# A hybrid decoder layer on eight cores: a new order at the start, LayerNorm rows by products, and a ring of 17 slots

## The chip, the cores and the metric

The kernel runs on the eight cores of one Trainium2 chip. The metric is the device time of the slowest core, in microseconds (us). The cores do not exchange data: each works out 64 of the 512 tokens, and what it needs of the tokens before them it computes again.

## What is computed

One layer of a decoder, with x of 512 tokens x 2048 channels (`D_MODEL`), all float32. Cut to what matters:

```python
proj = x @ w_in
q, k, v, g_attn, x_rnn, g_rnn, m_attn, m_rnn = jnp.split(proj, SPLIT_POINTS, axis=-1)
attn = sliding_window_attention(q, k, v, sinks, rel_bias)        # 16 heads of 64, 4 kv heads, window 128
y_attn = (attn * jax.nn.silu(g_attn)) @ w_attn_out
h = rg_lru(causal_depthwise_conv(x_rnn, conv_w, conv_b), w_r, b_r, w_i, b_i, lru_lambda)
y_rnn = (h * jax.nn.silu(g_rnn)) @ w_rnn_out
mixed = jax.nn.sigmoid(m_attn) * y_attn + jax.nn.sigmoid(m_rnn) * y_rnn
out = mixed @ w_out
return layer_norm(DEEPNORM_ALPHA * x + out, ln_g, ln_b)
```

`rg_lru` has, per channel block of 128, two gates r and i = sigmoid(block product + bias), a = exp(-8 r softplus(-lambda)), u = sqrt(1 - a^2) i x, and the scan h[s] = a[s] h[s-1] + u[s] over all 512 positions.

## The kernel before

**Work.** Every core needs the recurrence over all positions up to its own, so it computes the RG-LRU branch for 512 positions (16 channel blocks t of 128 channels), keys and values for 192 positions, and everything else for its own 64 tokens. The recurrence and the keys before its own tokens run as three products with operands split into a high and a low part of type fp32r (hi x hi, hi x lo, lo x hi: `recurrence_part`, L903 to L905, and `previous_keys`, L912 to L914). ScalarE makes the high parts (L410 to L436), VectorE the low parts (L592 to L614). For the own tokens the weights stay float32: an "own unit" is 512 KB of weights, 128 rows x 1024 columns, taken by two products of 64 x 512 columns on the two halves of the array's columns (`own_unit`, L940). There are 208 of them, in groups: q, ga (attention gate), gr (recurrence gate, two halves), ma, at, mr (merge gates and attention output, two halves each), rn (recurrence output, into the bank misc) and out.

**Stages.** The list `STEPS` gives the order on each engine: ("A", 0..7), the eight units of x with the recurrence products of blocks 0 and 1; ("K", 0..7), eight units of key and value weights; then blocks t = 2..15 with four steps each, (t, 0) and (t, 2) the two halves of the recurrence products, (t, 1) and (t, 3) batches of own units, with the gate products of block t-1 (L951 to L953) after (t, 0); and the tail ("T", 0..7) with the last rn units and the out units. `BATCH` says which own units each batch takes: `AMONG_KEYS` gives 3, 3, 2, 2 units to the batches after keys 1, 3, 5 and 7, the rest is spread evenly by `SHARES` over the blocks 2 to 14, and (15, 3) takes five of the `HELD` rn units.

**Transfers.** SyncE (SP) issues all units of 512 KB in the order `STREAM` (L371) into a ring `raw` of `RING` = 16 slots, and waits for each slot's last user (`slot_free`). xt, the split x of 64 KB per partition, is last used by block 15; its place is then `raw_more`, 16 further slots, of which eight come free with each half of block 15. The first three units are issued in six pieces (L358, L361): x's two halves of 256 KB, and the first weights of blocks 0 and 1 in pieces of 128 and 384 KB. GpSimd (POOL) issues the rows of the attention bias, and at L401, after the attention, four broadcasts of the LayerNorm rows to 64 partitions each, 256 KB, into `ln_gb`.

**The recurrence of a block.** `convolution_begin` (ScalarE, L444) and three taps (VectorE, L622), the gate products on PE, `gate_sigmoids` (L463, L464), `decays` (L472 the squared decay by Exp, L475 Tanh, L476 Exp), `gate_input` (L636), `norm_square` (L641), `norm_root` (L480), and `recurrence` (L647 to L660: the reset at the core's start, a product, the scan at L653, and the own columns of h into h_own at L660). rec and drive have `NR` = 2 buffers, so the sigmoids of block t wait for the scan of block t-2.

**Groups.** The groups use the two halves of `own_bank` in turn; the first unit of a group waits until the group before last has been read (`bank_turn`, `read_of`). Unit 0 of at 1 so waits for the sigmoid of ma 1 (ScalarE, L494), which stands behind the gate sigmoids in ScalarE's order.

**Around it.** Before the first data arrives, seven products of 64 x 64 x 256 on zeros (L1006, L1007) run on PE. The LayerNorm at the end mixes the two halves of the partitions with two constant matrices of `half_constants`, which come with `lasting`, 260 KB, issued ahead of x unit 6.

Of the kernel before, what the change touches and what calls it, by code (L numbers as in the profile page):

```python
# [12 lines left out]
P = 128  # L13
# [13 lines left out]
SPAN = 256  # L27
# [6 lines left out]
RING = 16  # L34
# [17 lines left out]
BEFORE += [(("rn", p), k) for p in range(2) for k in range(HK)]  # L52
HELD = [(("rn", p), k) for p in range(2) for k in range(HK, KT - 2)]
# [5 lines left out]
AMONG_KEYS = 3, 3, 2, 2  # L59
BATCHES = [("K", j) for j in range(1, XU, 2)] + [(t, j) for t in range(2, KT - 1) for j in (1, 3)]  # L60
BATCH = {b: [BEFORE.pop(0) for _ in range(n)] for b, n in zip(BATCHES, AMONG_KEYS)}
SHARES = [-(-len(BEFORE) * i // (len(BATCHES) - XU // 2)) for i in range(len(BATCHES) - XU // 2 + 1)]
BATCH |= {b: BEFORE[first:last] for b, first, last in zip(BATCHES[XU // 2:], SHARES, SHARES[1:])}
# [3 lines left out]

ATT = 3

ITEMS, STREAM = [], []  # L70
for step in STEPS:
    c, j = step
    if c == "A":
        STREAM.append(("x", j, 0))
        if j in (0, XU // 2 - 1):
            STREAM += [("wx", t, int(j > 0)) for t in range(2)]
        ITEMS.append(("first", j, 0))
    elif c == "K":
        STREAM.append(("kv", j, 0))
        if j == XU // 2:  # L80
            STREAM.append(("wx", 2, 0))
        ITEMS.append(("keys", j, 0))
        if step in BATCHES:
            STREAM += [("own", g, k) for g, k in BATCH[step]]
            ITEMS += [("own", g, k) for g, k in BATCH[step]]
    elif c == "T":
        STREAM += [("own", g, k) for g, k in TAIL[j]]
        ITEMS += [("own", g, k) for g, k in TAIL[j]]
    elif j in (1, 3):
        STREAM += [("own", g, k) for g, k in BATCH[step]]  # L90
        ITEMS += [("own", g, k) for g, k in BATCH[step]]
    else:

        if (c, j) != (KT - 1, 2):
            STREAM.append(("wx", c, 1) if j == 0 else ("wx", c + 1, 0))
        ITEMS.append(("rec", c, j // 2))
# [20 lines left out]
def wx_number(t, h):  # L117


    return t + 5 if t < 2 else 2 * t + h + 3  # L120
# [7 lines left out]
def free_after(item):  # L128

    kind, a, b = item  # L130
    if kind == "x":
        return DONE["first", a, 0] - 0.5
    if kind == "kv":
        return DONE["keys", a, 0]
    if kind == "wx" and a < 2:
        return DONE["first", (XU // 2 - 1) * b, 0] - 0.4
# [8 lines left out]
free += [(DONE["rec", KT - 1, k // HK], RING + k, ("rec", KT - 1, k // HK)) for k in range(KT)]  # L145
# [16 lines left out]
def hybrid_layer(nc, x_units, kv_units, wx_units, own_units, gate_units, lasting, passing, one_hot,  # L162
                 ln, out):
    with ExitStack() as ctx:
# [28 lines left out]
        NR = 2  # L193
# [19 lines left out]
        ident = lasting_sb[:, 0:3 * P].rearrange("p (a n) -> p a n", a=3)  # L213
        chan_sb = lasting_sb[:, 3 * P:3 * P + 8 * KT].rearrange("p (t n) -> p t n", n=8)
        keep_sb = lasting_sb[:, 3 * P + 8 * KT:LASTING]
        scales = sb("scales", [P, 3, KT])
# [22 lines left out]
        sig_mr = sb("sig_mr", [P, 2, CHUNK])  # L239

        q_tok = g_rnn[:, 0, :]
        g_attn = g_rnn[:, 0, :]
        warm = g_rnn_t[:, :, :].rearrange("p k n -> p (k n)")
        WARM_UP = 7
# [15 lines left out]
        kv_used = sem("kv_used")  # L260
        bank_read = [sem("bank_read0"), sem("bank_read1")]
        zeros_ready = sem("zeros_ready")
        first_landed = [sem(f"first_landed{i}") for i in range(6)]
# [29 lines left out]
        last_landed = sem("last_landed")  # L293
        x_scaled = sem("x_scaled")
# [12 lines left out]
        def landed_count(item):  # L307

            return 16 * (TURN[AT[item]] - (SLOT[AT[item]] in SLOT[:3]))
# [6 lines left out]
        def split_of(t):  # L316

            return (kv_hi, kv_lo) if t == 1 else (wx_hi, wx_lo)

# [8 lines left out]
        def _(sp_eng):  # L328
            def slot_free(s):
# [5 lines left out]
                if kind == "x":  # L335
                    sp_eng.wait_ge(x_lo_ready, x_number(UK * a + 1))
                elif kind == "wx":
                    sp_eng.wait_ge(wx_lo_ready, wx_number(a, b))
                elif kind == "kv":
                    sp_eng.wait_ge(items_done, DONE["keys", a, 0])  # L340
                else:
                    sp_eng.wait_ge(items_done, DONE[before])

            for s, item in enumerate(STREAM):
                kind, a, b = item
                if kind == "x":
                    src = x_units[a]
                elif kind == "kv":
# [5 lines left out]
                if s == 0:  # L354

                    for piece in range(2):
                        cols = slice(S * piece, S * piece + S)
                        sp_eng.dma_start(raw_of(("x", 0, 0))[:, cols], x_units[0][:, cols]).then_inc(first_landed[piece], 16)  # L358
                        cols = slice(0, UK * P) if piece == 0 else slice(UK * P, UNIT)
                        for t in range(2):  # L360
                            sp_eng.dma_start(raw_of(("wx", t, 0))[:, cols], wx_units[2 * t][:, cols]  # L361
                                             ).then_inc(first_landed[2 + 2 * piece + t], 16)
                if s < 3:
                    continue
                if item == ("x", 6, 0):
                    sp_eng.dma_start(lasting_sb[:, :], lasting).then_inc(lasting_landed, 16)
# [17 lines left out]
        def _(pool):  # L384
# [13 lines left out]
            pool.wait_ge(attn_saved, 2)  # L398
            for n in range(2):
                for half in range(2):  # L400
                    pool.dma_start(ln_gb[OWN * half:OWN * half + OWN, n, :, :].rearrange("p a n -> p (a n)"),  # L401
                                   ln[n, half].partition_broadcast(OWN)).then_inc(last_landed, 16)

        @block.scalar
        def _(act):
            A = nc.scalar.activation

            def x_high_first(k):
                act.wait_ge(first_landed[k], 16)
                A(xt[:, k, 0, :], raw_of(("x", 0, 0))[:, S * k:S * k + S], ACT.Copy).then_inc(x_hi_ready, 1)  # L410

            def wx_high_first(piece, t):
                act.wait_ge(first_landed[2 + 2 * piece + t], 16)
                cols = slice(0, UK * P) if piece == 0 else slice(UK * P, UNIT)
                A(split_of(t)[0][:, 0, cols], raw_of(("wx", t, 0))[:, cols], ACT.Copy).then_inc(wx_hi_ready, 1)
# [31 lines left out]
            def gate_high(t):  # L447
                act.wait_ge(gate_landed[t % 2], 16 * (t // 2 + 1))
                if t >= 1:
                    act.wait_ge(gates_done, t)  # L450
                A(gate_hi[:, :], gate_raw[:, t % 2, :], ACT.Copy).then_inc(gate_hi_ready, 1)

            def convolved_high(t):
                act.wait_ge(conv_tap, 3 * t + 3)
                if t >= 1:
                    act.wait_ge(gates_done, t)
                A(xc_hi[:, :], xc[:, t % 2, :], ACT.Copy).then_inc(xc_hi_ready, 1)

            def gate_sigmoids(t):
                act.wait_ge(gates_done, t + 1)  # L460
                if t >= NR:
                    act.wait_ge(scan_done, t - NR + 1)
                A(rec[:, t % NR, :], gate_bank[:, 0, :], ACT.Sigmoid, bias=chan_sb[:, t, 5:6]).then_inc(sig_r_ready, 1)  # L463
                A(drive[:, t % NR, :], gate_bank[:, 1, :], ACT.Sigmoid, bias=chan_sb[:, t, 6:7]).then_inc(sig_i_ready, 1)  # L464

            def decays(t):
                act.wait_ge(sig_r_ready, t + 1)
                if t == 0:
                    act.wait_ge(scales_ready, 3)
                else:  # L470
                    act.wait_ge(norm_sq_ready, t)
                A(decay_sq[:, :], rec[:, t % NR, :], ACT.Exp, scale=scales[:, 2, t:t + 1]).then_inc(decay_sq_ready, 1)  # L472
                if t >= 1:
# [15 lines left out]
            def group_sigmoid(g):  # L489
# [5 lines left out]
                elif kind == "mr":  # L495
                    act.wait_ge(attn_saved, 2)
# [12 lines left out]
            for step in STEPS:  # L509
                c, j = step  # L510
                if c == "A":
                    if j == 0:
                        for piece in range(2):
                            x_high_first(piece)
                            wx_high_first(piece, 0)
                            wx_high_first(piece, 1)
                    else:
                        x_high(j)
                    if j == XU // 2 - 1:
# [65 lines left out]
        def _(dve):  # L585
            V = nc.vector

            def x_low_first(k):
                dve.wait_ge(x_hi_ready, k + 1)
                whole = raw_of(("x", 0, 0))[:, S * k:S * k + S]  # L590
                V.tensor_copy(x_own[:, k, :], whole[:, S - OWN:S])
                V.tensor_tensor(xt[:, k, 1, :], whole, xt[:, k, 0, :], ALU.subtract).then_inc(x_lo_ready, 1)  # L592

            def wx_low_first(piece, t):
                dve.wait_ge(wx_hi_ready, 2 * piece + t + 1)
                cols = slice(0, UK * P) if piece == 0 else slice(UK * P, UNIT)
                hi, lo = split_of(t)
                V.tensor_tensor(lo[:, 0, cols], raw_of(("wx", t, 0))[:, cols], hi[:, 0, cols], ALU.subtract).then_inc(wx_lo_ready, 1)
# [12 lines left out]
            def wx_low(t, h):  # L611
                dve.wait_ge(wx_hi_ready, wx_number(t, h))
# [25 lines left out]
            def norm_square(t):  # L638
                dve.wait_ge(decay_sq_ready, t + 1)
                dve.wait_ge(tanh_ready, t + 1)  # L640
# [3 lines left out]
            def recurrence(t):  # L644
                dve.wait_ge(decay_ready, t + 1)
# [31 lines left out]
            def softplus_end():  # L677
# [11 lines left out]
                for n, factor in enumerate((-LRU_C, LRU_C, -2.0 * LRU_C)):  # L689
# [70 lines left out]

            def sum_stats(p):
# [3 lines left out]
            V.memset(warm, 0.0).then_inc(zeros_ready, 1)  # L765
            for step in STEPS:
                c, j = step
                if c == "A":
                    if j == 0:
                        for piece in range(2):  # L770
                            x_low_first(piece)
                            wx_low_first(piece, 0)
                            wx_low_first(piece, 1)
                    else:
                        x_low(j)
                    if j == XU // 2 - 1:
# [42 lines left out]
                elif j == 2 and c != "T":  # L819
                    if c + 1 < KT:  # L820
# [59 lines left out]
            dve.wait_ge(last_landed, 64)  # L880
# [12 lines left out]
        def _(pe):  # L893
# [12 lines left out]

            def previous_keys(u):
# [17 lines left out]
            def residual(p):  # L925


                for k in (HK * p, HK * p + 4, HK * p + 1, HK * p + 5, HK * p + 2, HK * p + 6, HK * p + 3, HK * p + 7):
                    n, b = k % HK // 4, k % 4
                    mm(own_bank[OWN * n:OWN * n + OWN, bank_turn(("out", p))[0], b * P:b * P + P], x_own[:, k, :], ident[:, 0, :],  # L930
# [276 lines left out]
```

## Time and profile before

| what | value |
|---|---|
| runs shown (3) | 447.75 to 471.67 us, median 448.99 |
| profiled execution | 448.3 us |
| its span, core 1, the slowest | 446.5 us (the other cores 443.7 to 445.6) |
| PE busy | 429.2 us, 96% |
| ScalarE, VectorE busy | 210.9 us, 47%; 195.1 us, 44% |
| moved | 139.73 MB, mean 313 GB/s |

The rows are of the profiled execution on core 1; times in them count from the span's start. An engine is busy while an instruction of it runs; the idle time ahead of an instruction is put down to what ended it. The DMA share is the mean busy share of the core's 16 DMA engines. A float32 product leaves two records, an fp32r product one.

### The profile page before, as it was taken

The numbers are of one execution on the slowest core, as the hardware profiler recorded it, in microseconds if no ns is written. First come the engines' busy times: TensorE is split into PE (matmuls) and PEld (weight loads), VectorE is DVE, ScalarE is ACT, GpSimd is POOL, SyncE is SP. The second block draws the span as 40 slices with busy tenths as digits, with TensorE's granted clock in tenths as the row PEclk, the third lists the DMA queues.
The fourth block names the chain that finished last, engine by engine and source line by source line (L and its number), as shares of the span: only waits on it lengthen the run. The fifth ranks groups of instructions, "written<-read, shape, count | busy, mean of one in ns | idle before, by whom it ended". The sixth has DMA issues, their size and how long they took to land.

```text
span 446.5 us, 5029 instructions; the slowest of 8 cores (443.7 to 446.5 us)
## 1 busy us (share of the span) xinstructions
PE 429.2 (96%) x1920; PEld 241.3 (54%) x1920; DVE 195.1 (44%) x300; ACT 210.9 (47%) x277; POOL 7.2 (2%) x17
## 2 busy tenths in 40 slices
PE   8899999999999999999999999999999999998983
PEld 4674546565555555565656555655555555643321
DVE  3656644546726351534444342625252525443003
ACT  4534159644655554635364544455455555671000
POOL 0000030000000001000000000000000000000000
PEclk9999999999999999999999999999999999999997
DMA  7999999999999999999999999999999999999991
GB/s 225 314 322 342 326 294 307 330 345 335 318 320 348 336 310 300 342 327 343 338 305 322 325 328 295 309 306 321 313 316 304 310 331 317 338 344 327 326 305 54
DMA packets 41043, 139.73 MB, mean 313 GB/s; under 512 B 4683, under 2 KB 7276, under 8 KB 41020
## 3 DMA queue, kind: packets, MB, share of 16 engines
q1 hardware_dynamic: 40220, 137.27, 94.6%
q0 software_dynamic: 800, 2.15, 1.9%
q8 instruction: 15, 0.25, 0.3%
q14 instruction: 8, 0.07, 0.0%
HBM read 138.56 MB, written 0.84 MB: 312 GB/s over the span
## 4 chain that ended last, share of the span: by engine, by line
PE 80%; DMA 12%; DVE 3%; ACT 2%; SPq 2%; issue 1%; DVEq 0%
PE own_bank L940 30%; PE xr_bank L903 13%; PE xr_bank L904 11%; PE xr_bank L905 11%; PE misc L940 5%; DMA raw<-kv_units 4%; DMA raw<-own_units 4%; DMA raw<-x_units 3%; PE gate_bank L951 2%; PE gate_bank L953 2%; PE gate_bank L952 2%; SPq L371 1%; PE own_bank L921 1%; PE misc L980 1%; DVE kv_lo L609 1%
## 5 line engine op out<-in xcount | busy, mean ns | idle before, releaser
L940 PE MATMUL own_bank<-raw,x_own 128*64 128x512 f32 x512 | 115.4, 596 | 0.0
L903 PE MATMUL xr_bank<-xt,wx_hi 128*128 128x512 f32 x240 | 97.6, 407 | 2.3 <-DVE xt L604 2.3
L904 PE MATMUL xr_bank<-xt,wx_hi 128*128 128x512 f32 x240 | 94.2, 392 | 0.0
L905 PE MATMUL xr_bank<-xt,wx_lo 128*128 128x512 f32 x240 | 93.8, 391 | 0.0
L940 PEld LDWEIGHTS own_bank<-raw,x_own 128*64 128x64 f32 x512 | 34.8, 137 | 67.0 <-issue 66.6
L903 PEld LDWEIGHTS xr_bank<-xt,wx_hi 128*128 128x128 f32 x240 | 45.2, 188 | 33.6 <-issue 21.3
L622 DVE SCALAR_TENSOR_TENSOR xc<-xr_bank,lasting_sb,xc 128x511 f32<-128x511 f32 (+2 forms) x48 | 35.9, 748 | 46.2 <-ACT xc L444 45.0
L614 DVE TENSOR_TENSOR wx_lo<-raw,wx_hi 128x1024 fp32r<-128x1024 f32 x29 | 35.4, 1222 | 46.0 <-ACT wx_hi L436 45.9
L905 PEld LDWEIGHTS xr_bank<-xt,wx_lo 128*128 128x128 f32 x240 | 45.2, 188 | 10.0
L904 PEld LDWEIGHTS xr_bank<-xt,wx_hi 128*128 128x128 f32 x240 | 45.3, 189 | 8.5
L463 ACT ACTIVATE rec<-gate_bank,lasting_sb 128x512 f32<-128x512 f32 x16 | 11.0, 688 | 81.2 <-PE gate_bank L953 81.2
L636 DVE TENSOR_TENSOR drive<-drive,xc 128x512 f32<-128x512 f32 x16 | 11.1, 693 | 72.3 <-ACT drive L464 72.3
L444 ACT ACTIVATE xc<-xr_bank,lasting_sb 128x512 f32<-128x512 f32 x16 | 12.4, 774 | 61.9 <-PE xr_bank L905 61.9
L436 ACT ACTIVATE wx_hi<-raw 128x1024 fp32r<-128x1024 f32 x29 | 30.2, 1043 | 1.8 <-DMA raw<-wx_units 1.8
L940 PE MATMUL misc<-raw,h_own 128*64 128x512 f32 x128 | 28.9, 596 | 1.8 <-DVE h_own L660 1.8
L463 ACT ACT_TABLE_LOAD x16 | 20.5, 1283 | 0.3
L472 ACT ACT_TABLE_LOAD x16 | 20.5, 1283 | 0.3
L480 ACT ACT_TABLE_LOAD x16 | 20.5, 1283 | 0.3
L653 DVE TENSOR_TENSOR_SCAN norm<-rec,drive 128x512 f32<-128x512 f32 x16 | 19.6, 1225 | 1.7
L940 PEld LDWEIGHTS misc<-raw,h_own 128*64 128x64 f32 x128 | 8.7, 137 | 18.8 <-issue 16.1
L428 ACT ACTIVATE kv_hi<-raw 128x1024 fp32r<-128x1024 f32 x8 | 8.4, 1055 | 19.0 <-DMA raw<-kv_units 13.9
L940 PE MATMUL own_bank<-raw,mixed_t 128*64 128x512 f32 x64 | 15.0, 598 | 2.2 <-DMA raw<-own_units 2.0
(148 smaller groups left out, 411.3 us busy)
## 6 DMA issues: line engine op xcount, KB each, us to landing
raw<-own_units SPq DMA_DIRECT2D x192, 512.0 KB, 13.1
raw<-wx_units SPq DMA_DIRECT2D x30, 512.0 KB, 12.6
raw_more<-own_units SPq DMA_DIRECT2D x16, 512.0 KB, 15.0
raw<-kv_units SPq DMA_DIRECT2D x8, 512.0 KB, 17.7
raw<-x_units SPq DMA_DIRECT2D x7, 512.0 KB, 13.8
gate_raw<-gate_units SPq DMA_DIRECT2D x16, 128.0 KB, 15.4
ln_gb<-ln POOLq DMA_DIRECT2D x4, 256.0 KB, 10.4
raw<-wx_units SPq DMA_DIRECT2D x2, 384.0 KB, 6.9
```

The source lines that it names most:

```text
L436: A(split_of(t)[0][:, h, :], raw_of(("wx", t, h)), ACT.Copy).then_inc(wx_hi_ready, 1)
L444: A(xc[:, t % 2, :], xr_bank[:, t % 2, :], ACT.Identity, scale=chan_sb[:, t, 3:4], bias=chan_sb[:, t, 4:5]).then_inc(conv_begun, 1)
L463: A(rec[:, t % NR, :], gate_bank[:, 0, :], ACT.Sigmoid, bias=chan_sb[:, t, 5:6]).then_inc(sig_r_ready, 1)
L472: A(decay_sq[:, :], rec[:, t % NR, :], ACT.Exp, scale=scales[:, 2, t:t + 1]).then_inc(decay_sq_ready, 1)
L480: A(norm[:, :], norm[:, :], ACT.Sqrt).then_inc(norm_ready, 1)
L614: V.tensor_tensor(lo[:, h, :], raw_of(("wx", t, h)), hi[:, h, :], ALU.subtract).then_inc(wx_lo_ready, 1)
L622: V.scalar_tensor_tensor(xc[:, t % 2, back:S], xr_bank[:, t % 2, 0:S - back], chan_sb[:, t, 3 - back:4 - back], xc[:, t % 2, back:S], ALU. ...
L653: V.tensor_tensor_scan(norm[:, :], rec[:, t % NR, :], drive[:, t % NR, :], 0.0, ALU.mult, ALU.add).then_inc(scan_done, 1)
L903: mm(bank, hi, xt[:, k, 0, :], start=(k == 0), stop=False)
L904: mm(bank, hi, xt[:, k, 1, :], start=False, stop=False)
L905: return mm(bank, lo, xt[:, k, 0, :], start=False, stop=(k == KT - 1))
L940: ins = mm(bank[rows], tokens[:, k, :], weights[:, CHUNK * n:CHUNK * n + CHUNK], start=(k == 0 and kind != "out"), stop=(k == last))
```

## The change

1. The first three units are put together anew on the host: `first` 0 and 1 hold one k tile of x and the weights for k tiles 0 and 1, or 2 and 3, of block 0 and 1, `first` 2 the weights for k tiles 4 to 7. Each is one transfer of 512 KB. VectorE makes the high parts of block 0's first weights, and `recurrence_first` takes lo x hi ahead of hi x lo for k = 0.
2. The warm-up is five products of 128 x 128 x 256 on ones; the memset writes 256 columns instead of 1024.
3. Ten own units of q: 2, 2 after the x units 5 and 7 (two stages earlier than before), then 2, 2, 1, 1 among the keys, instead of 3, 3, 2, 2 among the keys.
4. Two rn units (half 1, k = 6 and 7) move from the batches of the blocks to `TAIL` 1, which has seven units instead of five. The batches 2 to 14 are shared out anew.
5. The ring has 17 slots; the slots in xt's place come free tile by tile (`prefix_used`).
6. rec and drive have one buffer each. The squared decay is a product on VectorE after the decay. The gate products signal each half.
7. The LayerNorm rows come as four transfers of one row (4 KB). In (9, 1) and (9, 3) `spread_rows` spreads them over 64 partitions by eight products of one row of ones with one row of 512 columns into misc; ScalarE copies misc to ln_gb.
8. The halved constants are worked out by VectorE at (8, 2); `lasting` has 132 KB.

The core of the diff:

```diff
-RING = 16
+RING = 17
-BEFORE += [(("rn", p), k) for p in range(2) for k in range(HK)]
-HELD = [(("rn", p), k) for p in range(2) for k in range(HK, KT - 2)]
+BEFORE += [(("rn", p), k) for p in range(2) for k in range(HK - 2 * p)]
+HELD = [(("rn", p), k) for p in range(2) for k in range(HK - 2 * p, KT - 2)]
-AMONG_KEYS = 3, 3, 2, 2
-BATCHES = [("K", j) for j in range(1, XU, 2)] + [(t, j) for t in range(2, KT - 1) for j in (1, 3)]
+AMONG_FIRST = 2, 2, 2, 2, 1, 1
+BATCHES = [("A", j) for j in (5, 7)] + [("K", j) for j in range(1, XU, 2)] + [(t, j) for t in range(2, KT - 1) for j in (1, 3)]
...
     if c == "A":
-        STREAM.append(("x", j, 0))
-        if j in (0, XU // 2 - 1):
-            STREAM += [("wx", t, int(j > 0)) for t in range(2)]
+        STREAM += [("first", 0, 0), ("first", 1, 0)] if j == 0 else [("x", j, 0)]
+        if j == 1:
+            STREAM.append(("first", 2, 0))
+        if j == XU // 2 - 1:
+            STREAM += [("wx", t, 1) for t in range(2)]
         ITEMS.append(("first", j, 0))
+        if step in BATCHES:
+            STREAM += [("own", g, k) for g, k in BATCH[step]]
+            ITEMS += [("own", g, k) for g, k in BATCH[step]]
...
-free += [(DONE["rec", KT - 1, k // HK], RING + k, ("rec", KT - 1, k // HK)) for k in range(KT)]
+free += [(DONE["rec", KT - 1, k // HK] - (HK - 1 - k % HK) / HK, RING + k, ("prefix", k, 0)) for k in range(KT)]
...
-        NR = 2
+        NR = 1
...
-        WARM_UP = 7
+        warm = sig_ma[:, 0, 0:SPAN]
+        WARM_UP = 5
...
             pool.wait_ge(attn_saved, 2)
+            pool.memset(ones[:, :], 1.0).then_inc(ones_ready, 1)
             for n in range(2):
-                for half in range(2):
-                    pool.dma_start(ln_gb[OWN * half:OWN * half + OWN, n, :, :].rearrange("p a n -> p (a n)"),
-                                   ln[n, half].partition_broadcast(OWN)).then_inc(last_landed, 16)
+                for p in range(2):
+                    pool.dma_start(ln_rows[n][OWN * p:OWN * p + 1, :, :].rearrange("p a n -> p (a n)"), ln[n, p:p + 1, :]
+                                   ).then_inc(ln_landed, 16)
...
-                A(decay_sq[:, :], rec[:, t % NR, :], ACT.Exp, scale=scales[:, 2, t:t + 1]).then_inc(decay_sq_ready, 1)
...
             def norm_square(t):
+                dve.wait_ge(decay_ready, t + 1)
+                V.tensor_tensor(decay_sq[:, :], rec[:, t % NR, :], rec[:, t % NR, :], ALU.mult).then_inc(decay_sq_ready, 1)
+                dve.wait_ge(tanh_ready, t + 1)
...
+                if c == LN and j in (2, 3):
+                    act.wait_ge(ln_spread, j - 1)
+                    A(ln_gb[:, j - 2, :, :], misc[:, :, :], ACT.Copy).then_inc(ln_saved, 1)
...
+            def spread_rows(n):
+                if n == 0:
+                    pe.wait_ge(ones_ready, 1)
+                    pe.wait_ge(ln_landed, 64)
+                    pe.wait_ge(gr_saved, 2)
+                else:
+                    pe.wait_ge(ln_saved, 1)
+                for half in range(2):
+                    rows = slice(OWN * half, OWN * half + OWN)
+                    for p in range(2):
+                        row = slice(OWN * p, OWN * p + 1)
+                        ins = mm(misc[rows, p, :], ones[row, :], ln_rows[n][row, half, :], start=True, stop=True)
+                ins.then_inc(ln_spread, 1)
...
                     if k == 0 and kind == "rn":
-                        pe.wait_ge(gr_saved, 2)
+                        pe.wait_ge(ln_saved, 2)
```

## Rows read from the trace of the kernel before

**Rows 1.** Windows: start:end, length, busy of PE, PEld, DVE, ACT, POOL, PEclk, DMA share, GB/s.

```profile
1.90:8.00 6.10, 6.01 (x14) 3.01 (x14) 1.38 (x5) 1.52 (x4) 0.00 (x0) 1.00 0.78 199
8.00:20.00 12.00, 9.88 (x35) 7.31 (x35) 7.94 (x12) 6.93 (x8) 0.00 (x0) 1.00 1.00 339
...
160.00:185.00 25.00, 25.00 (x119) 14.56 (x118) 10.55 (x16) 13.06 (x18) 2.08 (x4) 1.00 1.01 307
185.00:290.00 105.00, 104.17 (x458) 59.81 (x454) 46.23 (x68) 51.71 (x65) 0.00 (x0) 1.00 0.99 324
290.00:375.60 85.60, 85.60 (x375) 47.62 (x375) 33.63 (x49) 45.35 (x58) 0.00 (x0) 1.00 0.99 313
375.60:437.70 62.10, 58.23 (x286) 25.77 (x284) 17.05 (x26) 17.84 (x23) 0.00 (x0) 1.00 0.95 318
437.70:446.50 8.80, 1.69 (x8) 0.75 (x8) 4.19 (x10) 0.20 (x1) 0.00 (x0) 0.69 0.16 60
```

**Rows 2.** Waits of PE: what waited, for whom: us in total, times, longest.

```profile
PE xr_bank L903 <- DVE xt L604: 2.3, 3, 1.3
PE own_bank L940 <- DMA raw<-own_units: 2.0, 4, 1.4
...
PE misc L940 <- DVE h_own L660: 1.8, 1, 1.8
PE misc L912 <- DVE kv_lo L609: 1.1, 1, 1.1
...
PE own_bank L940 <- ACT sig_ma L494: 0.8, 1, 0.8
```

**Rows 3.** The chain that ended last: start, us, what.

```profile
97.82 1.45 PE misc L980 x16
99.27 5.30 PE own_bank L940 x24
...
418.37 19.32 DMA raw<-own_units
```

**Rows 4.** Transfers of own units issued in 60:100, 200:250, 290:330, 330:375 (last: us to landing).

```profile
raw<-own_units SPq DMA_DIRECT2D x19, 512.0 KB, 18.4
...
raw<-own_units SPq DMA_DIRECT2D x26, 512.0 KB, 10.9
...
raw<-own_units SPq DMA_DIRECT2D x22, 512.0 KB, 7.5
...
raw<-own_units SPq DMA_DIRECT2D x25, 512.0 KB, 8.5
```

**Rows 5.** Transfers issued from 0 to 375.6 us.

```profile
raw<-own_units SPq DMA_DIRECT2D x175, 512.0 KB, 12.5
...
ln_gb<-ln POOLq DMA_DIRECT2D x4, 256.0 KB, 10.4
...
lasting_sb<-lasting SPq DMA_DIRECT2D x1, 260.0 KB, 15.6
```

**Rows 6.** Timeline of the start: start, us, instruction [idle before, what ended it].

```profile
3.42 0.63 ACT L410 ACTIVATE xt<-raw 128x512 fp32r<-128x512 f32 x1 [1.40 <-DMA raw<-x_units]
...
7.00 0.42 ACT L415 ACTIVATE wx_hi<-raw 128x256 fp32r<-128x256 f32 x1 [2.95 <-DMA raw<-wx_units]
...
8.15 0.79 PE L903 MATMUL xr_bank<-xt,wx_hi 128*128 128x512 f32 x1
```

**Rows 7.** The second key unit: its issue, its us to landing, its split, its first product.

```profile
16.57 0.68 SPq L371 DMA_DIRECT2D raw<-kv_units  x1
...
raw<-kv_units SPq DMA_DIRECT2D x1, 512.0 KB, 17.5
...
34.80 1.06 ACT L428 ACTIVATE kv_hi<-raw 128x1024 fp32r<-128x1024 f32 x1 [5.14 <-PE xr_bank L905]
...
37.17 0.50 PE L912 MATMUL misc<-kv_hi,xt 128*128 128x512 f32 x1 [1.11 <-DVE kv_lo L609]
```

**Rows 8.** The costliest groups of the page: the gate sigmoid and the gate input.

```profile
L463 ACT ACTIVATE rec<-gate_bank,lasting_sb 128x512 f32<-128x512 f32 x16 | 11.0, 688 | 81.2 <-PE gate_bank L953 81.2
L636 DVE TENSOR_TENSOR drive<-drive,xc 128x512 f32<-128x512 f32 x16 | 11.1, 693 | 72.3 <-ACT drive L464 72.3
```

More of the change, by code:

```diff
@@ L135, in free_after @@
     if kind == "wx" and a < 2:
[L136 removed]
+        return DONE["first", XU // 2 - 1, 0] - 0.4
     if kind == "wx":
@@ L340, in slot_free @@
                     sp_eng.wait_ge(items_done, DONE["keys", a, 0])
+                elif kind == "prefix":
+                    if a % HK < HK - 1:
+                        sp_eng.wait_ge(prefix_used, a - a // HK + 1)
+                    else:
+                        sp_eng.wait_ge(items_done, DONE["rec", KT - 1, a // HK])
                 else:
@@ L406, in _, with first_high @@
             A = nc.scalar.activation
[L408 to L415, printed above, removed]
+            def first_high(u):
+                item = ("first", u, 0)
+                act.wait_ge(landed_sem(item), landed_count(item))
+                if u < 2:
+                    A(xt[:, u, 0, :], raw_of(item)[:, 0:S], ACT.Copy).then_inc(x_hi_ready, 1)
+                for t in (1,) if u < 2 else (0, 1):
+                    hi, lo, whole = first_weights(u, t)
+                    A(hi, whole, ACT.Copy).then_inc(wx_hi_ready, 1)
             def x_high(u):
@@ L512, in _ @@
                     if j == 0:
[L513 to L516, printed above, removed]
+                        first_high(0)
+                        first_high(1)
                     else:
                         x_high(j)
+                    if j == 1:
+                        first_high(2)
                     if j == XU // 2 - 1:
@@ L769, in _ @@
                     if j == 0:
[L770 to L773, printed above, removed]
+                        first_low(0)
+                        first_low(1)
                     else:
                         x_low(j)
+                    if j == 1:
+                        first_low(2)
                     if j == XU // 2 - 1:
@@ L905, in recurrence_part, with recurrence_first @@
                 return mm(bank, lo, xt[:, k, 0, :], start=False, stop=(k == KT - 1))
+            def recurrence_first(t):
+                hi, lo = (part[:, 0, 0:P] for part in split_of(t))
+                bank = xr_bank[:, t % 2, :]
+                if t == 0:
+                    pe.wait_ge(first_hi_ready, 1)
+                    pe.wait_ge(x_hi_ready, 1)
+                else:
+                    pe.wait_ge(wx_hi_ready, 1)
+                mm(bank, hi, xt[:, 0, 0, :], start=True, stop=False)
+                pe.wait_ge(wx_lo_ready, t + 1)
+                mm(bank, lo, xt[:, 0, 0, :], start=False, stop=False)
+                if t == 0:
+                    pe.wait_ge(x_lo_ready, 1)
+                mm(bank, hi, xt[:, 0, 1, :], start=False, stop=False)
             def previous_keys(u):
```

173 lines of the change are left out of this document (103 added, 70 removed).

## The prediction, made before the change was timed

> **What bounds it now.** I read the windows of the trace first, then TensorE's waits, then the chain that ended last, then the transfers. TensorE (PE) is busy 25.00 of 25.00, 104.17 of 105.00 and 85.60 of 85.60 us in three stretches between 160 and 375.6 us [rows 1], and its waits in the whole execution that the table lists come to single microseconds [rows 2]. Yet the DMA share is about 1.00 from 8 to 375.6 us too [rows 1], so the reader has to ask which of the two waits for the other. The time from issue to landing answers. It is 18.4 us between 60 and 100 us, falls to 10.9 and 7.5, and is 8.5 from 330 to 375 us [rows 4]: the queue in front of the DMA engines has shrunk to about five units of 512 KB, because a transfer may only start when PE gives a slot of the ring back. At 375.6 us, 175 own units have been issued [rows 5], and the plan in the code uses 160 ahead of block 15: the ring is full. So PE sets the pace up to there. From 375.6 us on the sides change: xt becomes 16 more slots, everything left is issued, the last unit takes 19.32 us from its issue and lands at 437.7 [rows 3], and PE waits for own units four times, 2.0 us together, all at the end [rows 2]. That stretch moves 318 GB/s x 62.1 us = 19.7 MB, 37.7 units, 1.65 us each [rows 1]. After it 8.80 us are left [rows 1], which no edit touches but the wait for the LN rows, long fulfilled.
>
> The sum is made against this execution: 448.3 us, of which the span is 446.5, so 1.8 lie around it. It stands 0.7 under the median of the runs, 448.99.
>
> **Two prices.** 24 records of own units take 5.30 us [rows 3]. A float32 product of 512 columns leaves two records, an own unit is two products, so this is six units: 0.88 us a unit, 0.44 a product.
>
> **The start.** Between 1.9 and 8 us the DMA moves 199 GB/s, then 339 [rows 1]: 6.1 x (1 - 199/339) = 2.5 us are lost, and the first weights are split at 7.00 and used at 8.15 [rows 6]. Six issues become three, with the same bytes. What the low rate comes from no row says; the gain g lies between 0 (the rate stays, whatever the pieces) and 2.5 (all of it came from the small ones). Only the first pair of weight pieces is as small as 128 KB, so I stay under the middle: g = 1.
>
> The four own units put ahead of the first key unit take 4 x 0.524 MB at 339 GB/s = 6.2 us of DMA, but give PE 4 x 0.88 = 3.5 us of work. The second key unit landed at 16.57 + 17.5 = 34.1 [rows 7]. It would land at 34.1 + 6.2 - g - 0.4 (0.128 MB of constants no longer loaded ahead of it) = 38.9. The split before TensorE's use takes 37.17 - 34.80, 2.4 [rows 7], so PE could go on at 41.3. Before, PE went on at 37.17, and with four more units done it would have been 40.7. So this costs 0.6. Bounds: with g = 0 it costs 1.6; from the other side, if nothing of it is late and the waits for xt (2.3) and kv_lo (1.1) go [rows 2], 3.4 are gained. The row of the 17.5 us queue is the nearest: **-0.6**. The denser warm-up can bring the faster products earlier, but the first ones wait for data, so I count it inside these bounds.
>
> **The wait for sig_ma** (0.8, [rows 2]) stands in block 10, where the second half of the `at` units starts too early after the sigmoid; the new shares put one more unit of 0.88 in front of it: **+0.8** (0 if the sigmoid is later, 0.8 at most).
>
> **The LN rows.** Four transfers of 256 KB go [rows 5], in which the stretch 160 to 185 fell to 307 GB/s [rows 1]; eight products of one row, 64 columns by 512, come into block 9. None like it is in the trace. In pairs, as the own units run, they take 8 x 0.44 = 3.5 us. The score products of 64x64 take 1.45 us for 16 records of 192 columns [rows 3], or 3.9 us for 512 columns: nearly the same. One at a time it is 7.0, four at once 1.8. I take **-3.5**, by both rows. Two copies by ScalarE, a memset and the four small transfers lie in gaps: ScalarE waits 81.2 us over 16 blocks ahead of the gate sigmoids alone [rows 8], 5 us a block. The second row product waits for the first copy, with a half block of recurrence products between them. The Trainium skill, "TensorE: Matmul & The Clock Gate", Part 3: Packing small matmuls, has products on different row and column tiles of the array run concurrently; by that rule four would share a slot, and the sum would come out 1.7 us lower. The score products, on two tiles, agree only as far as pairs.
>
> **At no cost.** One rec and drive buffer: the gate sigmoids wait for the scan of the block before, and behind them in ScalarE's queue stand the group sigmoid and the decays, for which PE would wait at the next gates. The 5 us of idle time cover it; gone, each block would pay the missing part. The squared decay on VectorE costs 693 ns [rows 8] behind the same cover, VectorE being under half busy in every long stretch of [rows 1]. The halves of the identity are worked out at block 8, long before the last products. SP gets 14 more waits at the freed prefix, each at its place in the issue order. The sigmoid of mr and the first rn unit wait for LN copies that are some blocks old by then.
>
> **Moved units, ring, prefix.** Two rn units go from ahead of block 15 to behind it: PE gets there 2 x 0.88 = 1.8 earlier, but two units more are left to land, and a 17th slot takes one back. The bytes saved, 1.05 - 0.02 + 0.13 MB at 0.318 MB/us [rows 1, 5] = 3.7 us, are worth up to three units that have landed by then (with g), none if the queue is at its floor. It is 7.5 and then 8.5 [rows 4], so at no hard floor at the end: I take two. The prefix comes free tile by tile, up to a half block earlier; over that half block, 5.5 us, the rate can rise from 313 to 318 or 339 [rows 1]: 0.1 to 0.5, I take 0.4. The wait for h_own, 1.8 [rows 2], is filled by the two units, but lies under the transfers.
>
> **Sum.** PE: -0.6 + 0.8 - 3.5 = -3.3, with +1.8 for the moved units: block 15 begins 1.5 us later. Left to land: +2 - 1 - 2 = -1 unit, -1.65; prefix -0.4. The last landing moves by +1.5 - 1.65 - 0.4 = -0.55: span 446.0, time 447.8. As a second reading, PE's own path behind block 15 is +1.5 + 1.8 - 1.8 - 2.0 (waits for own units) = -0.5. Both end together, so neither can come much lower without the other.
>
> **Rivals.**
> - *The start pays in full*: +3.4 in place of -0.6. PE is 4.0 earlier, and the transfers, by the bytes alone, 2.5 + 3.7 = 6.2; PE is the later: 443.8. For it: the low rate of the first 6 us; against: the row of 17.5 us, under which the key units wait.
> - *Four row products at once*: 1.7 less: 446.1. For it: their four tiles differ; against: two of four share columns.
> - *Row products one at a time* (the other side): 3.5 more in block 9, 451.3. It decides from 4.0 us on: above this the change is slower than before. For it: operands of one row have no row in the trace; against: the score products.
> - *The new start does nothing* (g = 0): 1.0 more, 448.8, no change. For it: x's first half was in use at 3.42, the first weights, issued right behind, only at 7.00 [rows 6]; if the way from issue to landing is long in itself, the new form pays it too.
>
> **Chances.** The forecast 0.45 (own range 445.3 to 450.3), start in full 0.17, four at once 0.13, one at a time 0.12, nothing at the start 0.13. The range takes in 443.8 and 451.3 with about a microsecond at either end: 442.5 to 452.5. A measurement of this kernel can tell about 2%, 9 us, from no change; only several bounds together reach that: faster 0.04, slower 0.03, the rest 0.93.
>
> **What will show it.** The first real product well ahead of 8.15 (start); the wait ahead of the second key unit, over 1.1 (key units late); no wait for sig_ma; eight products in block 9 within 3 to 4 us; the last own unit landing half a microsecond earlier, and still a wait for own units in the tail. A landing time that does not move although PE enters block 15 later would make the forecast wrong: then the DMA, not PE, had set the pace all along. So would a new wait for a gate sigmoid or a scan.

## The result and the profile after

The changed kernel is slower: the ratio of its time to that of the kernel before, measured beside it, is 1.0056, 95% interval 1.0042 to 1.007, that is +2.5 us. (In ten of the 21 executions of either kernel, and in all of two experiments below, some cores have a lower granted clock, 0.81 over a long stretch where a trace shows it, and the time is 20 us or more longer: ratios and comparisons of cores leave these out, and the medians of all 21 runs, 452.09 and 450.61 us, mix both kinds.) Forecast were 447.8 us, half a microsecond faster than the profiled execution of before, 448.3; by the ratio it is 450.8, within the stated 442.5 to 452.5, but a loss where a gain was forecast. The profiled execution of the changed kernel takes 451.84 us, its span is 450.0 us on core 5; the spans of the eight cores have a median of 447.5, against 444.2 before.

The windows of core 5, columns as in [rows 1]. The start moves 261 GB/s where it moved 199, and in the long middle PE no longer has the 0.83 us of idle time that it had from 185 to 290 us:

```profile
1.90:8.00 6.10, 6.03 (x16) 4.05 (x14) 2.05 (x6) 1.35 (x4) 0.00 (x0) 1.00 0.90 261
...
185.00:290.00 105.00, 105.00 (x471) 59.91 (x470) 49.84 (x77) 52.27 (x64) 0.00 (x0) 1.00 0.99 307
```

The waits of PE on the same core, as [rows 2]. The waits for the sigmoid sig_ma and for kv_lo are gone and that for h_own is 0.7 where it was 1.8. A new one stands second among the waits for another engine's result: 2.0 us for `g_rnn`, on every core, at line 1019, where PE transposes q in block 2 and waits for VectorE to have copied q out of its bank:

```profile
PE own_bank L1002 <- DMA raw<-own_units: 3.4, 7, 1.0
PE xr_bank L949 <- DVE xt L636: 2.7, 3, 1.1
PE misc L1019 <- DVE g_rnn L899: 2.0, 1, 2.0
...
PE misc L1002 <- DVE h_own L693: 0.7, 1, 0.7
```

The timeline of core 5 around that wait tells how it comes about. The gate sigmoids of block 1, with their table load, now stand behind the scan of block 0 (`NR` = 1). All of ScalarE's work after them is later in relation to that scan, the split of the next weights with it, and VectorE, which takes its work in order, reaches the copy of q only at 84.03. PE had come to it at 82.7:

```profile
73.53 1.23 DVE L686 TENSOR_TENSOR_SCAN norm<-rec,drive 128x512 f32<-128x512 f32 x1
...
74.83 1.28 ACT L487 ACT_TABLE_LOAD   x1 [2.13 <-DVE norm L686]
76.13 0.69 ACT L487 ACTIVATE rec<-gate_bank,lasting_sb 128x512 f32<-128x512 f32 x1
...
82.17 0.69 DVE L672 TENSOR_TENSOR decay_sq<-rec 128x512 f32<-128x512 f32 x1
...
84.03 0.68 DVE L899 COPY g_rnn<-own_bank 128x512 f32<-128x512 f32 x1
...
84.77 0.66 PE L1019 MATMUL misc<-lasting_sb,g_rnn 128*128 128x128 f32 x4 [2.03 <-DVE g_rnn L899]
```

In the kernel before (core 1) the load ran ahead of the scan and the sigmoid beside it, and the copy ended at 84.22, before PE came:

```profile
74.52 1.28 ACT L463 ACT_TABLE_LOAD   x1
75.33 1.23 DVE L653 TENSOR_TENSOR_SCAN norm<-rec,drive 128x512 f32<-128x512 f32 x1
75.82 0.69 ACT L463 ACTIVATE rec<-gate_bank,lasting_sb 128x512 f32<-128x512 f32 x1
...
83.54 0.68 DVE L853 COPY g_rnn<-own_bank 128x512 f32<-128x512 f32 x1
...
84.85 0.60 PE L958 MATMUL misc<-lasting_sb,g_rnn 128*128 128x128 f32 x4
```

The wait has a sequel. Two windows of 86.0 to 88.6 us, first core 5, then core 1 (the granted clock stands third from the end): core 5 runs at 0.50, the lower level of 1.2 GHz, core 1 at 1.00, though both had waited 2.0 us:

```profile
86.00:88.60 2.60, 2.60 (x9) 0.73 (x7) 2.20 (x6) 1.29 (x2) 0.00 (x0) 0.50 1.05 369
...
86.00:88.60 2.60, 2.60 (x16) 1.00 (x16) 2.23 (x4) 1.42 (x4) 0.00 (x0) 1.00 0.95 303
```

To see where the time went on all cores, I took the start of each half block of recurrence products from the timelines of both profiled executions, subtracted, and took out 0.87 us for each own unit that stands ahead of it in one kernel and not in the other:

| PE's arrival at | shift, median of 8 cores (least to most) | what lies ahead of it |
|---|---|---|
| block 2, second half | -1.2 (-2.0 to +0.7) | the start, keys, first units |
| block 3 | +2.3 (+0.9 to +4.7) | the copy of q |
| block 9 | +2.3 | nothing new |
| block 9, second half | +3.3 | four row products |
| block 10 | +4.3 | four row products |
| block 10, second half | +3.2 | no wait for sig_ma |
| block 15 | +3.2 (+1.8 to +5.5) | nothing new |

Between the first two rows three cores lose 2.2 us and five lose 3.9: the wait alone, or the wait and the clock. With two units fewer ahead of it, block 15 begins 1.5 us later as it stands, and from there to the end the median core takes 72.6 us in place of 71.0. The two parts, 1.5 and 1.6 us, make up nearly all of the 3.3 us by which the median span grew.

The transfers of own units in the four stretches of [rows 4], now on core 5. The time to landing falls to 8.2 us already by 200 to 250 us; from there on it does not get shorter:

```profile
raw<-own_units SPq DMA_DIRECT2D x19, 512.0 KB, 18.2
...
raw<-own_units SPq DMA_DIRECT2D x25, 512.0 KB, 8.2
...
raw<-own_units SPq DMA_DIRECT2D x21, 512.0 KB, 10.2
...
raw<-own_units SPq DMA_DIRECT2D x25, 512.0 KB, 11.2
```

The last own unit of that core, in the chain that ended last, lands at 441.2, where on core 1 of the kernel before it was 437.7 [rows 3]:

```profile
422.94 18.25 DMA raw_more<-own_units
```

### The profile page after: what moved, and what is told of

It is laid out like the page before. It is cut to its first block, busy times and chain, and to the rows that moved or that the text cites. A ratio compares the mean times of both kernels' runs of the same rounds, so it can differ in the third digit from the quotient of the medians.

```text
span 450.0 us, 5065 instructions; the slowest of 8 cores (446.2 to 450.0 us)
## 1 busy us (share of the span) xinstructions
PE 431.7 (96%) x1932; PEld 241.3 (54%) x1932; DVE 206.9 (46%) x324; ACT 203.6 (45%) x263; POOL 7.2 (2%) x18
## 4 chain that ended last, share of the span: by engine, by line
PE 81%; DMA 7%; DVE 4%; ACT 4%; issue 1%; SPq 1%; DVEq 0%; ACTq 0%
PE own_bank L1002 31%; PE xr_bank L949 13%; PE xr_bank L950 11%; PE xr_bank L951 11%; DMA raw_more<-own_units 4%; PE misc L1002 4%; DMA raw<-x_units 3%; PE own_bank L983 2%; PE gate_bank L1014 1%; PE gate_bank L1013 1%; PE gate_bank L1015 1%; PE misc L974 1%; SPq L393 1%; ACT L498 1%; DVE norm L686 1%
## 5 line engine op out<-in xcount | busy, mean ns | idle before, releaser
L1002 PE MATMUL own_bank<-raw,x_own 128*64 128x512 f32 x512 | 117.5, 604 | 0.0
L668 DVE TENSOR_TENSOR drive<-drive,xc 128x512 f32<-128x512 f32 x16 | 11.1, 692 | 70.8 <-ACT drive L489 70.8
L1002 PE MATMUL misc<-raw,h_own 128*64 128x512 f32 x120 | 27.0, 596 | 0.7 <-DVE h_own L693 0.7
L1002 PE MATMUL own_bank<-raw,mixed_t 128*64 128x512 f32 x68 | 16.5, 600 | 3.4 <-DMA raw<-own_units 3.4
```

The lines of the kernel that those rows point to most:

```text
L1002: ins = mm(bank[rows], tokens[:, k, :], weights[:, CHUNK * n:CHUNK * n + CHUNK], start=(k == 0 and kind != "out"), stop=(k == last))
```

## The experiments

The theory was: PE sets the pace up to block 15, so the new wait and the clock behind it, and the row products, arrive there in full; what lies behind block 15 is set by the number of units left to land, and bytes saved earlier change nothing there. The rivals were that the bytes alone set the end, and, for the wait, that the square on VectorE or the earlier start makes it and not the single buffer.

**The wait taken away.** `e1_q_copy_first`: the changed kernel, with the copy of q at the head of its step.

```diff
                 elif j == 2 and c != "T":
+                    if READ_AT["q", 0] == step:
+                        dve.wait_ge(items_done, DONE["own", ("q", 0), KT - 1])
+                        V.tensor_copy(q_tok, own_bank[:, bank_turn(("q", 0))[0], :]).then_inc(bank_read[...], 1)
                     if c == KT // 2:
...
-                    if READ_AT.get(g) == step and g[0] == "q":
...
```

> The changed kernel with one edit: VectorE copies q out of its bank at the head of step (2, 2) and no longer behind the recurrence work of that step. Theory: the 2.0 us wait of TensorE for this copy in block 2, and the stretch at half clock that some cores show right behind it, are carried to the end by TensorE. The wait is gone, no stretch of block 2 below full clock, block 15 begins 2.2 to 3.5 us earlier on every core, the time is about 3.3 us under that of the changed kernel, so 0.8 us under the kernel before (ratio 0.998). Rival, the transfers set the end by their bytes alone: block 15 begins earlier, the last landing does not move, ratio 1.0056 as for the changed kernel.

Measured: ratio 0.9978 (0.9954 to 1.0002). The wait for `g_rnn` is in no core's list, and no core is below full clock from 80 to 100 us. Block 3 begins 1.0 us earlier than before, where the changed kernel began it 2.3 later; the last landing comes some 2 to 6 us sooner. So the whole loss of the change hung on this one copy; whether a gain of 1.0 us is left is not clear of the noise. That the bytes alone set the end is out.

**What makes the wait.** `e7_square_by_exp` puts the square back on ScalarE. `e10_before_one_buffer` and `e11_before_one_buffer_dve_square` take the kernel before and put in one buffer, and one buffer with the square on VectorE. `e2_ring16_two_buffers` is the changed kernel with two buffers and 16 slots; `e2_ring16`, with 16 slots and one buffer, is beside it.

```diff
# e10: the kernel before
-        NR = 2
+        NR = 1
...
         drive = sb("drive", [P, NR, S])
+        sb("place_of_second_buffers", [P, 2, S])
# e2_ring16_two_buffers: the changed kernel (e2_ring16: the first edit alone)
-RING = 17
+RING = 16
...
-        NR = 1
+        NR = 2
```

> The changed kernel with the squared decay by Exp on ScalarE again, as before; rec and drive keep one buffer each. Theory: the single buffer makes the wait of block 2, since the gate sigmoids with their table load stand behind the scan of block 0; the square moves 0.7 us from VectorE's side of the chain to ScalarE's, so the wait stays at about 2 us and the time is that of the changed kernel, ratio 1.0056. Rival, the square on VectorE is the cause: wait 1.3 us or less, time 0.7 to 2 us less, ratio 1.001 to 1.004.

> The kernel before with one buffer each for rec and drive, and nothing else (the places of the second ones stay empty). Theory: the sigmoids of block 1 wait for the scan of block 0 and come some 2.1 us later (scan over at 76.6, table load of 1.28 us, against 75.8 in the kernel before); the copy of q was 0.6 us ahead of TensorE, so TensorE waits about 1.5 us in block 2: ratio 1.003, up to 1.006 where half clock follows. Rival, the wait needs the other parts of the change (the earlier start, the square): no wait, ratio 1.000.

> The kernel before with one buffer each for rec and drive and the squared decay as a product on VectorE. Theory: as with one buffer alone, a wait of 1.3 to 1.7 us in block 2, ratio 1.003 to 1.006. Rival, the square adds its 0.69 us: wait 2.2 us, ratio 1.005 to 1.008.

> The changed kernel with a ring of 16 slots. Theory: what is left to land when TensorE enters block 15 sets the tail, so one slot less is one unit more, 1.65 us: about 4.1 us over the kernel before (ratio 1.009), last landing 1.65 us later than with 17. Rival, the bytes alone set the end: the same time as with 17 slots, ratio 1.0056, last landing unmoved.

> The changed kernel with 16 slots and two buffers each for rec and drive, as before. Theory: the gate sigmoids of block 1 no longer wait for the scan of block 0, the copy of q comes 0.7 us earlier, and the wait in block 2 is 1.3 us in place of 2.0; the other 0.7 are the square on VectorE and the earlier arrival of TensorE. Time 0.7 us under the run with 16 slots and one buffer. Rival, the square alone is late: wait 2.0 us as in the changed kernel and no gain; rival, the single buffer alone: no wait at all and 2 to 3 us less.

Measured: with the square by Exp 1.0062 (1.0018 to 1.0105), and of the six cores at full clock five wait 2.0 to 2.2 us and one 0.8: the square is not what counts. The two kernels with one buffer put into the kernel before came out at 1.058 and 1.056. This is the price of the granted clock of 0.81, which four cores of the profiled execution have in a long stretch from about 90 us on, as this window of core 0 of the first shows:

```profile
96.00:100.00 4.00, 4.00 (x17) 3.03 (x17) 0.00 (x0) 0.07 (x1) 0.00 (x0) 0.81 1.01 360
```

Their cores at full clock show the wait itself. Core 2 of the kernel before with one buffer, waits of PE:

```profile
PE misc L941 <- DVE h_own L661: 2.8, 1, 2.8
...
PE misc L959 <- DVE g_rnn L854: 1.4, 1, 1.4
```

It is 1.4 on all four of them (1.5 expected), 1.2 with the square on VectorE, and from block 2 to block 3 PE loses 1.6 and 1.4 us. So the single buffer alone makes the wait. The rest up to 2.0 fits PE's reaching block 2 1.2 us earlier in the changed kernel; no run separates it. The wait for h_own in the tail grows too, to 2.8 from 1.8, by the same buffer.

The ring of 16 alone: 1.0113 (1.0046 to 1.018), within the expected direction, but its interval touches that of the changed kernel, and its start came out 0.7 us worse, so it doesn't price the slot. The same ring with two buffers: 1.0004 (0.9976 to 1.0032), with no wait for `g_rnn` at all. That is the rival of the single buffer alone: I had expected 1.3 us to be left. Its timeline on core 1 shows why; the load and the sigmoid no longer stand behind the scan:

```profile
72.71 1.28 ACT L487 ACT_TABLE_LOAD   x1
...
73.52 1.23 DVE L686 TENSOR_TENSOR_SCAN norm<-rec,drive 128x512 f32<-128x512 f32 x1
74.00 0.69 ACT L487 ACTIVATE rec<-gate_bank,lasting_sb 128x512 f32<-128x512 f32 x1
```

Beside the first run, which has 17 slots and no wait either, its tail (from block 15 to the end, median of the cores) is 73.8 us against 72.3: by this pair a slot is worth 1.5 us, close to the 1.65 that the forecast gave it. The pair with the wait doesn't show it: `e2_ring16` has 72.8 against the changed kernel's 72.6, with block 15 beginning 0.8 later.

**The wait put in.** `e12_before_q_copy_late`: the kernel before with three memsets on VectorE ahead of the copy; they came out at 0.91 us each, 3.3 us from the first to the end of the last.

```diff
                         dve.wait_ge(items_done, DONE["own", g, KT - 1])
+                        for n in range(3):
+                            V.memset(sig_ma[:, :, :], 0.0).then_inc(filled, 1)
+                            dve.wait_ge(filled, n + 1)
```

> The kernel before with three memsets of 1024 columns on VectorE ahead of the copy of q, some 2.7 us; they touch a place that is not in use then. Theory: the copy comes 2.1 us late for TensorE, which waits that long in block 2, some cores run at half clock for 2 to 4 us behind it, block 15 begins 2.1 to 3.6 us later and the time is 2.1 to 3.5 us more, ratio 1.005 to 1.008. Rival, the tail has room for it (the transfers set the end): ratio 1.000 to 1.001.

Measured: 1.0107 (1.0066 to 1.0148), above the expected ratio, as is the wait: 2.8 to 2.9 us in place of 2.1. From block 2 to block 3 PE loses 3.1 us where the clock stays up (core 6) and 4.7 where it falls (cores 0, 1 and 7), and block 15 begins 3.4 to 4.9 us later. So a wait at this place reaches the end, and the half clock adds 1.6 us on top. The tail has no room for it.

**The bytes.** `e3_no_ln_bytes`: the kernel before without the broadcasts; LayerNorm's scale and shift are left out, so its time is that of 1.05 MB less.

```diff
-            for n in range(2):
-                for half in range(2):
-                    pool.dma_start(ln_gb[...], ln[n, half].partition_broadcast(OWN)).then_inc(last_landed, 16)
+            pool.memset(ln_gb[:, 0, :, :], 1.0).then_inc(last_landed, 32)
+            pool.memset(ln_gb[:, 1, :, :], 0.0).then_inc(last_landed, 32)
```

> The kernel before without its four broadcasts of the LayerNorm rows: GpSimd fills their place with ones and zeros, so LayerNorm's scale and shift are left out of the computation; VectorE's work is the same. 1.05 MB less are moved, nothing else. Theory: the queue is at its floor long before block 15, so bytes saved at 175 us have no effect on the end: 0 to -0.5 us (ratio 0.999 to 1.000), own units landing sooner between 190 and 290 us and at the same time from block 15 on. The forecast's credit of two units: -3.3 us for 1.05 MB at 0.318 MB/us, bounded by TensorE's waits in the tail to about -2.0 us (ratio 0.9955).

Measured: 1.0017 (0.9984 to 1.005). The bytes bring nothing that can be measured; the credit of 0.9955 lies outside the interval. The landings of own units on core 1 in the stretches of [rows 4] show where it goes:

```profile
raw<-own_units SPq DMA_DIRECT2D x18, 512.0 KB, 18.2
...
raw<-own_units SPq DMA_DIRECT2D x26, 512.0 KB, 7.9
...
raw<-own_units SPq DMA_DIRECT2D x22, 512.0 KB, 7.1
...
raw<-own_units SPq DMA_DIRECT2D x25, 512.0 KB, 7.6
```

7.9 between 200 and 250 us in place of 10.9, and then 7.1 and 7.6 in place of 7.5 and 8.5: the queue is at its floor 50 us sooner and stays on it. When PE comes to block 15, five to seven units are under way on the cores 1 and 5, in the kernel before, in the changed one and in five of the runs here.

**The parts that were to bring time.** All start from the first run, with q copied first.

```diff
# e4, the rn units as before
-BEFORE += [(("rn", p), k) for p in range(2) for k in range(HK - 2 * p)]
+BEFORE += [(("rn", p), k) for p in range(2) for k in range(HK)]
# e5, the LN rows as before: four broadcasts, no spread_rows, no copies to ln_gb
# e6, the units of q as before
-AMONG_FIRST = 2, 2, 2, 2, 1, 1
+AMONG_FIRST = 0, 0, 3, 3, 2, 2
```

> The run with q copied first, and the two rn units put back ahead of block 15. Theory: each unit behind block 15 costs its landing, some 1.55 us, each ahead of it only TensorE's 0.87. Block 15 begins 1.7 us later than in the run with q copied first, the tail is 3.1 us shorter, the time 1.4 us less: ratio to the kernel before 0.9947. Rival, TensorE sets the tail, so a unit costs the same on either side: no change, 0.9978. Rival, the forecast's reading (bytes saved reach the end, and the tail has slack): no change or up to 0.5 us more.

> The run with q copied first, and the LayerNorm rows brought by four broadcasts again, without row products and copies. Theory: the eight row products take 1.0 us per batch and all of it goes to block 15, which begins 2.0 us earlier; the 1.05 MB more cost 0.4 us in the tail at most. Time 1.6 us less: ratio to the kernel before 0.9943. Rival, the bytes set the end: 3.3 us more for the 1.05 MB, ratio 1.005. The forecast's price of the products, 3.5 us, would give 3.1 less, 0.991.

> The run with q copied first, and the ten own units of q all among the keys again (3, 3, 2, 2), none in the first two blocks; whole first transfers and warm-up stay. Theory: the units in the first two blocks fill TensorE's waits for x and for the second key unit, and this is the 1.0 us by which block 2 begins earlier; without them block 2 begins where it did before, ratio 1.000, with a wait for kv_lo of about 1 us back. Rival, the forecast: four units ahead of the keys delay the second key unit and cost 0.6 us, so block 2 begins 1 to 2 us ahead of the kernel before, ratio 0.996 or less.

> Three edits of the changed kernel together: q copied first, the two rn units ahead of block 15, the LayerNorm rows by broadcasts. If each is worth what the theory says of it alone, they add up: 0.8 + 1.4 + 1.6 = 3.8 us under the kernel before, ratio 0.9915. If the tail then waits for TensorE and no longer for transfers, the second and third overlap: about 2.5 us under, 0.9945.

Measured: the rn units back 0.9993 (0.9972 to 1.0014), no gain over 0.9978. Block 15 begins 2 us later, as expected, but the median tail is only 1.3 us shorter in place of 3.1. PE no longer waits for own units; it waits 2.4 to 2.5 us for h_own, which the two units had covered, and behind that wait the clock falls on six of the eight cores. The same window on core 0, where it fell, and on core 3, where it did not:

```profile
403.00:410.00 7.00, 7.00 (x27) 2.15 (x26) 2.42 (x4) 0.60 (x1) 0.00 (x0) 0.76 1.00 331
...
403.00:410.00 7.00, 7.00 (x35) 2.23 (x31) 2.77 (x4) 0.60 (x1) 0.00 (x0) 1.00 0.98 332
```

Core 0 loses 7.0 x (1 - 0.76) = 1.7 us by it. The six cores have tails of 70.8 to 71.2 us; the two whose clock stays up, 3 and 5, have 69.2, and that is the 3.1 that was expected. So the price of a unit behind block 15 holds, and what makes the edit neutral is the lower clock behind the wait that the two units had covered. The rival, TensorE setting the tail, names the right time but not this cause.

The LN rows by broadcasts: 0.9956 (0.993 to 0.9981), block 15 begins 1.6 us earlier by work, the tail is 0.2 us longer. This agrees with the 2.0 us for the products and, with the 0.2 us, with the theory that 1.05 MB more cost next to nothing; the ratio went about two thirds of the way that I expected, and 0.9943 lies within its interval. In the changed kernel the first batch of row products on core 5 is one row of the timeline:

```profile
243.93 1.09 PE L1056 MATMUL misc<-sig_mr,ones 1*64 1x512 f32 x8
```

In the trace the first records of the four products start within 0.02 us of one another, and so do the second ones. Four products of two records each take 1.0 us, as PE's shifts at block 9 have it too, where four in pairs would take 4 x 0.44 = 1.8.

The units of q among the keys: 0.9985 (0.996 to 1.001), unclear against 0.9978; by the timelines block 2 begins 0.5 us ahead of the kernel before in place of 1.0, and the kv_lo wait of 1.1 is back. By these medians half of the start's gain is the whole first transfers with the warm-up, half the units in the first blocks; but the cores of this run lie between 2.0 us ahead and 1.2 behind, so the split is rough. The warm-up alone wasn't tried.

The three together (e8): 0.9947 (0.9918 to 0.9976). They do not add up to the 3.8 us: the wait for h_own is again 2.4 to 2.5 us, and the clock falls behind it on five cores, as in e4. With e5 it is the fastest version here; both are faster than the kernel before and the changed one, and each other's equal within the intervals.

## Why the prediction was wrong

**The wait that was costed at nothing.** This is the first step that failed: "The 5 us of idle time cover it; gone, each block would pay the missing part." The 5 us were a mean over 16 blocks. In block 2 there are none: the recurrences of blocks 0 and 1 run right behind one another, and before the change ScalarE went from block 0's last step straight into the table load and the sigmoids of block 1, while the scan of block 0 ended only at 76.56. I named what stands behind the sigmoids on ScalarE, but not what stands behind it on VectorE: the weights' low part, norm_square, and then the copy of q, 0.6 us ahead of PE before the change (the copy ended at 84.22, PE came at 84.85 on core 1). It cost 2.2 us on three cores, and 3.9 with the clock on the other five. From block 3 to block 15 the cover is there, and the step holds: no further wait came. Behind block 15 the same buffer makes h_own later (2.8 for 1.8 in e10), which the two moved units cover.

**The credit for bytes.** The second: "at no hard floor at the end: I take two" units, 3.3 us. The run without these bytes shows no gain, and the tail became 1.6 us longer where the forecast has 2.05 shorter. The step from 7.5 to 8.5 us in [rows 4] was read as a queue that still moves; e3 has 7.1 and then 7.6 there, so it is the scatter of a floor. Without the credit the forecast's own terms give 3.3 - 1.65 - 0.4 = 1.25 us more, and the run with q copied first has 1.3 (72.3 against 71.0). On the two cores of e4 whose clock stayed up the parts are 3.1 for the two units and, against the kernel before, 71.0 - 69.2 = 1.8 for the slot and the prefix together (forecast 2.05).

**The start.** Forecast -0.6, came +1.2. The first product is at 5.90 on core 5 (the earliest sign named), and by the forecast's own formula the rate of 261 GB/s is a gain of 6.1 x (261 - 199)/339 = 1.1 us, so g = 1 was well taken. The term that was too high is the landing of the second key unit: not 38.9, but 35.5 on core 5, 35.1 to 36.8 on the eight cores, when PE's own products ahead of its split had just ended; kv_lo is waited for on one core only, 0.3 us. On the cores 1 and 3 a new wait for x of 4.0 and 3.6 us has half clock behind it too: the granted clock has a mean of 0.86 there from 8 to 20 us.

**The LN rows.** Forecast -3.5, came -2.0. The end taken was the wrong one: four at once, not pairs. The rule that I weighed and set aside, from the Trainium skill, "TensorE: Matmul & The Clock Gate", Part 3: Packing small matmuls, holds: on different row and column tiles four products ran concurrently, 1.0 us for four of 512 columns here.

**The wait for sig_ma** went as forecast, +0.8 against 1.1 by the shift. **h_own, ring, half constants and the square** came as told: the wait for h_own shrank to 0.7, a slot is worth 1.5 us by one pair of runs, no wait for the half constants is in the list, and the square is worth nothing either way.

PE's sum, 3.3 later, met the 3.2 measured, but by luck, as errors cancel: +1.8 at the start, +1.5 at the row products, +0.3 at sig_ma, -3.5 in block 2. The time then missed by the tail, +1.6 in place of -2.05. Of the rivals, the four products at once came in their place, as one term; the loss came from none, since each had its place in the start or in block 9.

## What to carry to other kernels

Idle time of an engine that is to cover a new wait is read at the place of the wait, above all in the first block, where the pipeline fills, and followed through every in-order queue to the engine that sets the pace; a mean over blocks hides the one that has none. Where transfers wait for slots, look whether their time to landing is at a floor: bytes saved ahead of the floor don't reach the end. When a change is a loss, look for the one small wait; here moving one copy ahead in its queue turned +2.5 us into -1.0, the latter within the noise. And before work is moved away from a wait that it covers, count what the bare wait costs with the clock behind it, not the wait alone.

## What was not expected of the hardware

A single wait of 2.0 us in a stream of products that was otherwise dense brings some cores to a granted clock of 0.50 for two to four microseconds and leaves others at 1.00; it cost 1.6 us where it came (five cores of eight in the changed kernel, three of the four compared in e12), and 1.7 us behind the wait of 2.4 to 2.5 us in e4 (six of eight); behind the 1.8 us for h_own in the kernel before no core fell. Where the wait for the copy of q was gone, no core was below 1.00 from 80 to 100 us. The Trainium skill, "TensorE: Matmul & The Clock Gate", What's actually happening, has the throttled clock as the default that activity releases, and this agrees: the lower level followed an idle engine and went while it was busy. Why cores with the same wait differ is not settled by these runs.
